# The prologue's modulation rows partly on TensorE in one stretch with the first norm, and a reordered mLSTM stage

### Which function is being tuned?

```python
c_act = jax.nn.silu(c)
for layer in range(DEPTH):                                   # 2 layers
    mod = (c_act @ ada_w[layer] + ada_b[layer]).reshape(bsz, N_SUB, 3, D_MODEL)[:, :, :, None, :]

    def modulate(t, sub):                                    # scale is row 1, shift is row 0
        return rms_norm(t, norm_g[layer, sub]) * (1.0 + mod[:, sub, 1]) + mod[:, sub, 0]

    h = modulate(x, 0)
    x = x + HALF_STEP * (1.0 + mod[:, 0, 2]) * swiglu(h, ...)
    h = modulate(x, 1)
    ...                                                      # hybrid mixer in layer 0, mlstm_block in layer 1

def mlstm_block(h, w_up, conv_w, conv_b, wq, wk, wv, w_gates, b_gates, norm_g, skip, w_down):
    xm, z = jnp.split(h @ w_up, 2, axis=-1)
    xc = jax.nn.silu(causal_conv(xm, conv_w, conv_b))
    q, k, v = block_diag_linear(xc, wq), block_diag_linear(xc, wk), block_diag_linear(xm, wv)
    gates = q @ w_gates[:2048] + k @ w_gates[2048:4096] + v @ w_gates[4096:] + b_gates
    hh = mlstm_chunkwise(heads(q), heads(k), heads(v), i_pre, f_pre)     # decays, scores, numerator / denominator
    hh = head_layer_norm(hh, norm_g) + skip * xc
    return (hh * jax.nn.silu(z)) @ w_down
```

### What was edited?

The prologue's block is gone, and a new kind of first norm, `FirstModulated`, takes its place. The residual is loaded ahead of the modulation groups, the scale's groups ahead of the shift's, each group in a piece of three tiles and a piece of one. Of groups 2, 3 and 0 VectorE takes five of eight blocks and TensorE multiplies the other three as `c_act` column times 128x512 block into a row in PSUM; group 1 is VectorE's whole. The sum of VectorE's part goes into the same row by one more matmul, ScalarE copies the row, and TensorE turns it into columns. The reciprocal of the norm's root is taken between groups 0 and 1, and the direct products of group 0 come before the matmuls that lay the root out as a row. In the mLSTM stage the last SiLU comes ahead of the copies of the folded weights, the gates wait for each SiLU by itself, the first head's last two score blocks come after the decay columns and row, the first head's `centred` comes after the gate rows, and each head's last `normed` comes after the weighting of its last score blocks. Several semaphores are shared between both ends.

```diff
@@ first_block removed; FirstModulated added @@
+class FirstModulated(Modulated):
+    OWN = {2: 5, 3: 5, 0: 5, 1: 8}
+    SCALE, SHIFT = (2, 3), (0, 1)
+    PIECES = [(2, 0, 3), (2, 3, 1), (3, 0, 3), (3, 3, 1), (0, 0, 3), (0, 3, 1), (1, 0, 3), (1, 3, 1)]
+    ROW_BANK, COLUMNS_BANK = (6, 7, 2, 3), (4, 0)
+    def __init__(self, K, gain, scale, shift, first):
+        K.sq_parts = None
+        super().__init__(K, gain, scale, shift)
+        self.first = first
...
+        self.steps = 0
+        self.begin()
...
+    def by_dve(self, dve, group):
+        K, v = self.K, self.K.nc.vector
+        self.arrived(dve, group, 0)
+        for k in range(self.OWN[group]):
+            if k == 2 * ADA_TILES - 2:
+                self.arrived(dve, group, k // 2)
+            block = self.ada[group][:, k // 2, (k % 2) * S:(k % 2 + 1) * S]
+            if k == 0:
+                ins = v.tensor_scalar(self.acc[:, group], block, K.c_act[:, k:k + 1], None, ALU.mult)
+            else:
+                dve.wait_ge(K.ada_step.sem, self.steps)
+                ins = v.scalar_tensor_tensor(self.acc[:, group], block, K.c_act[:, k:k + 1], self.acc[:, group], ALU.mult, ALU.add)
+            ins.then_inc(K.ada_step.sem, 1)
+            self.steps += 1
+    def row_mm(self, pe, group):
+        self.direct_mm(pe, group)
+        self.sum_mm(pe, group)
+    def direct_mm(self, pe, group):
+        K, mm = self.K, self.K.nc.tensor.matmul
+        row = K.ps[self.ROW_BANK[group]][0:1, :]
+        for k in range(self.OWN[group], 2 * ADA_TILES):
+            if k == self.OWN[group] or k % 2 == 0:
+                self.arrived(pe, group, k // 2)
+            mm(row, K.c_act[:, k:k + 1], self.ada[group][:, k // 2, (k % 2) * S:(k % 2 + 1) * S], start=k == self.OWN[group], stop=False)
+    def sum_mm(self, pe, group):
+        K, mm = self.K, self.K.nc.tensor.matmul
+        row = K.ps[self.ROW_BANK[group]][0:1, :]
+        order = (*self.SCALE, *self.SHIFT)
+        pe.wait_ge(K.ada_step.sem, sum(self.OWN[g] for g in order[:order.index(group) + 1]))
+        mm(row, K.ones[:, 0:1], self.acc[:, group], start=self.OWN[group] == 2 * ADA_TILES, stop=True).then_inc(K.ada_mm.sem, 1)
+    def row_act(self, act, group):
+        K = self.K
+        act.wait_ge(K.ada_mm.sem, {2: 1, 3: 2, 0: 4, 1: 5}[group])
+        K.nc.scalar.activation(self.rows[0:1, group, :], K.ps[self.ROW_BANK[group]][0:1, :], ACT.Copy).then_inc(K.ada_turned.sem, 1)
+    def columns(self, pe, bank, groups, copied):
+        K = self.K
+        for n, group in enumerate(groups):
+            pe.wait_ge(K.ada_turned.sem, copied + n)
+            for m in range(4):
+                last = K.nc.tensor.matmul(K.ps[bank][:, 4 * n + m:4 * n + m + 1], self.rows[0:1, group, m * P:(m + 1) * P], K.ones[0:1, 0:1],
+                                          start=n == 0 and m == 0, stop=True, skip_group_check=True)
+        last.then_inc(K.ada_mm.sem, 1)
+    def biased(self, dve, bank, group, n):
+        K = self.K
+        at = 4 * group
+        ada_b = K.cols_at["ada_b"][0] + at
+        dve.wait_ge(K.ada_mm.sem, n)
+        K.nc.vector.tensor_tensor(K.mods[:, at:at + 8], K.ps[bank][:, 0:8], K.cols[:, ada_b:ada_b + 8], ALU.add).then_inc(K.ada_out.sem, 1)
+    def begin(self):
+        K, nc, dram, tiny, squares = self.K, self.K.nc, self.K.dram, self.tiny, self.squares
+        K.sq_added.base = PRIMED
+        with one_block(K) as block:
+            @block.sync
+            def _(sp):
+                sp.dma_start(K.cols[:], dram["cols"]).then_inc(K.inputs_then_gates_loaded, 16)
+                sp.dma_start(K.consts[:], dram["consts"]).then_inc(K.inputs_then_gates_loaded, 16)
+                sp.dma_start(K.x[:], dram["x"]).then_inc(K.x_then_qk_loaded, 16)
+                for n, (g, t, c) in enumerate(self.PIECES):
+                    if n == len(self.PIECES) - 1:
+                        for j in range(2):
+                            load_tile(K, sp, self.first[0], self.first[1], j, j, None)
+                    if n >= 5:
+                        sp.wait_ge(K.ada_up_loaded[n % 5], 16)
+                    sp.dma_start(self.ada[g][:, t:t + c, :], dram["ada"][ADA_TILES * g + t:ADA_TILES * g + t + c].rearrange("t p n -> p t n")).then_inc(K.ada_up_loaded[n % 5], 16)
+                for j in range(2, RING):
+                    load_tile(K, sp, self.first[0], self.first[1], j, j, None)
+            @block.scalar
+            def _(act):
+                act.wait_ge(K.inputs_then_gates_loaded, 32)
+                nc.scalar.activation(K.c_act[:], K.cols[:, K.cols_at["c"][0]:K.cols_at["c"][0] + 16], ACT.Silu).then_inc(K.silu_done.sem, 1)
+                nc.scalar.activation(tiny[:, 4:5], K.consts[:, 0:1], ACT.Copy).then_inc(K.hi_done.sem, PRIMED)
+                root_table(K, act)
+                act.wait_ge(K.x_then_qk_loaded, 16)
+                for c in range(DC):
+                    squares.by_act(act, K.x[:, c:c + 1, :], c, c % 2)
+            @block.gpsimd
+            def _(pool):
+                nc.gpsimd.memset(tiny[:, 7:8], 0.0).then_inc(K.sq_added.sem, PRIMED)
...
+                for group in (*self.SCALE, self.SHIFT[0]):
+                    self.by_dve(dve, group)
+            @block.tensor
+            def _(pe):
+                pe.wait_ge(K.inputs_then_gates_loaded, 32)
+                pe.wait_ge(K.silu_done.sem, 1)
+                for group in self.SCALE:
+                    self.row_mm(pe, group)
...
+    def pe(self, pe):
+        K = self.K
+        self.sums_pe(pe)
+        self.direct_mm(pe, self.SHIFT[0])
+        self.row_of_roots(pe)
+        self.columns(pe, self.COLUMNS_BANK[0], self.SCALE, 1)
+        self.sum_mm(pe, self.SHIFT[0])
+        self.sum_mm(pe, self.SHIFT[1])
+        self.columns(pe, self.COLUMNS_BANK[1], self.SHIFT, 3)
+    def act(self, act, second_weights):
+        K = self.K
+        for group in self.SCALE:
+            self.row_act(act, group)
+        self.rms_act(act)
+        self.row_act(act, self.SHIFT[0])
+        split_hi(K, act, self.first[1], 0, 0, 0)
+        self.row_act(act, self.SHIFT[1])
+        second_weights()
+        act.wait_ge(K.ada_out.sem, 3)
+        for c in range(DC):
+            act.wait_ge(K.scaled.sem, K.scaled(c + 1))
+            K.nc.scalar.activation(K.h_hi[:, c, :], K.t[:, c, :], ACT.Identity, bias=self.shift[:, c:c + 1]).then_inc(K.h_hi_done.sem, 1)
+    def dve(self, dve, second_weights):
+        K, v = self.K, self.K.nc.vector
+        self.rms_dve(dve)
+        self.by_dve(dve, self.SHIFT[1])
+        self.biased(dve, self.COLUMNS_BANK[0], self.SCALE[0], 3)
+        dve.wait_ge(K.ada_out.sem, 2)
+        v.scalar_tensor_tensor(K.gain[:], self.scale, 1.0, self.gain, ALU.add, ALU.mult).then_inc(K.x_written.sem, 1)
+        split_lo(K, dve, self.first[1], 0, 0, 0)
+        second_weights()
+        dve.wait_ge(K.x_written.sem, K.x_written(1))
+        dve.wait_ge(K.rms_row.sem, K.rms_row(1))
+        for c in range(DC):
+            v.scalar_tensor_tensor(K.t[:, c, :], K.x[:, c, :], K.gain[:, c:c + 1], K.ps[self.ROW][:], ALU.mult, ALU.mult).then_inc(K.scaled.sem, 1)
+            if c == 1:
+                self.biased(dve, self.COLUMNS_BANK[1], self.SHIFT[0], 6)
+        for c in range(DC):
+            dve.wait_ge(K.h_hi_done.sem, K.h_hi_done(c + 1))
+            v.scalar_tensor_tensor(K.h_lo[:, c, :], K.t[:, c, :], self.shift[:, c:c + 1], K.h_hi[:, c, :].bitcast(F32),
+                                   ALU.add, ALU.subtract).then_inc(K.h_ready.sem, 1)
...
@@ -1703,17 +1808,17 @@
 
     def pe_last(self, pe):
         K, M = self.K, self.M
-        pe.wait_ge(self.qk_loaded, 16)
+        pe.wait_ge(self.qk_loaded, 16 + 16)
         for c in range(MLC):
             last = K.nc.tensor.matmul(K.ps[4 + c // HC][:, c % HC * P:(c % HC + 1) * P], M.wqk[:, c, 1, :], M.wqk[:, c, 0, :], start=True, stop=True)
         last.then_inc(self.fold_mm, 1)
 
     def act_last(self, act):
         K, M = self.K, self.M
+        self.silu(act, MLC)
         act.wait_ge(self.fold_mm, 1)
         for n in range(ML_H):
-            K.nc.scalar.activation(M.fold[:, n * HC:(n + 1) * HC, :], K.ps[4 + n][:].rearrange("p (c k) -> p c k", c=HC), ACT.Copy)
-        self.silu(act, MLC)
+            K.nc.scalar.activation(M.fold[:, n * HC:(n + 1) * HC, :], K.ps[4 + n][:].rearrange("p (c k) -> p c k", c=HC), ACT.Copy).then_inc(self.folded, 1)
 
 
 ML_SOFTPLUS = 12 + LOG1P_TERMS
@@ -1768,10 +1873,10 @@
         @block.tensor
         def _(pe):
             def gates():
-                pe.wait_ge(M.rest_loaded, 32)
+                pe.wait_ge(M.rest_loaded, 16 + 32)
                 pe.wait_ge(*M.through_ready)
-                pe.wait_ge(M.silu_done, 1 + MLC)
                 for c in range(MLC):
+                    pe.wait_ge(M.silu_done, c + 2)
                     for n, src in enumerate((xc[c], xm[:, c, ML_LEAD:])):
                         g, k = (2 * c + n) % 4, 2 * c + n
```

(97 more changed lines are left out.)

### What does the profiler show before the change?

How to read it: one execution, slowest core, us unless ns; L and a number is a source line. 1 busy time by engine, 2 the same in 40 slices (tenths; PEclk the granted TensorE clock), 3 DMA queues, 4 the chain that set the end, 5 groups by cost and what they waited for, 6 DMA issues and landing times. The chain is left out here.

```text
span 3615.3 us, 56099 instructions
## 1 busy us (share of the span) xinstructions
PE 3454.3 (96%) x22350; PEld 2800.3 (77%) x22350; DVE 1989.3 (55%) x2781; ACT 1182.0 (33%) x1728; POOL 365.1 (10%) x264
## 2 busy tenths in 40 slices
PE   5999999999999999998999999999988999999998
PEld 4888777878888788876678788877767887878886
DVE  6665566847664666564443433255666773454243
ACT  2222245423222322232242322233334543233231
POOL 1000003410000000010100000130103330010000
PEclk9999999999999999999999999999989999989999
DMA  5555322135554455421022223222210002223332
GB/s 221 198 187 190 118 76 76 47 99 183 189 199 152 158 198 203 154 85 53 1 98 94 84 96 107 90 81 86 63 43 6 7 7 66 93 65 99 93 95 74
DMA packets 103699, 382.72 MB, mean 106 GB/s; under 512 B 11360, under 2 KB 15072, under 8 KB 103136
## 3 DMA queue, kind: packets, MB, share of 16 engines
q1 hardware_dynamic: 103520, 380.15, 31.4%
HBM read 378.01 MB, written 2.10 MB: 105 GB/s over the span
## 5 line engine op out<-in xcount | busy, mean ns | idle before, releaser
L399 PE MATMUL bank<-h_hi,w_hi 128*128 128x512 f32 x2616 | 1031.2, 394 | 21.4 <-DVE w_lo L244 18.7
L400 PE MATMUL bank<-h_lo,w_hi 128*128 128x512 f32 x2616 | 1021.5, 390 | 0.0
L401 PE MATMUL bank<-h_hi,w_lo 128*128 128x512 f32 x2616 | 1021.4, 390 | 0.0
L244 DVE TENSOR_TENSOR w_lo<-w_raw,w_hi 128x1024 fp32r<-128x1024 f32 (+2 forms) x480 | 647.9, 1350 | 512.0 <-ACT w_hi L238 502.1
L238 ACT ACTIVATE w_hi<-w_raw 128x1024 fp32r<-128x1024 f32 (+2 forms) x480 | 526.5, 1097 | 377.2 <-PE bank L401 283.5
L399 PEld LDWEIGHTS bank<-h_hi,w_hi 128*128 128x128 f32 x2616 | 493.0, 188 | 139.1 <-DVE w_lo L244 23.0
L401 PEld LDWEIGHTS bank<-h_hi,w_lo 128*128 128x128 f32 x2616 | 492.9, 188 | 104.3
L400 PEld LDWEIGHTS bank<-h_lo,w_hi 128*128 128x128 f32 x2616 | 493.2, 189 | 102.3 <-issue 1.9
L399 PE MATMUL bank<-f_gu_hi,w_hi 128*128 128x512 f32 x704 | 279.4, 397 | 0.0
L401 PE MATMUL bank<-f_gu_hi,w_lo 128*128 128x512 f32 x704 | 279.1, 396 | 0.0
L400 PE MATMUL bank<-f_gu_lo,w_hi 128*128 128x512 f32 x704 | 279.1, 396 | 0.0
(11 more groups left out here) (609 smaller groups left out, 4596.3 us busy)
## 6 DMA issues: line engine op xcount, KB each, us to landing
ada_tiles<-in_ada SPq DMA_DIRECT2D x180, 512.0 KB, 4.2
w_raw<-in_gu SPq DMA_DIRECT2D x176, 512.0 KB, 4.4
w_raw<-in_dn SPq DMA_DIRECT2D x64, 704.0 KB, 4.2
w_raw<-in_w_ff SPq DMA_DIRECT2D x64, 512.0 KB, 3.6
w_raw<-in_w_hyb SPq DMA_DIRECT2D x36, 512.0 KB, 3.4
w_raw<-in_w_rkv SPq DMA_DIRECT2D x24, 512.0 KB, 3.5
w_raw<-in_w_attn SPq DMA_DIRECT2D x20, 512.0 KB, 3.6
ada_up<-in_ada SPq DMA_DIRECT2D x4, 2048.0 KB, 18.1
```

Of the source, the lines that this page charges most:

```text
L244: K.nc.vector.tensor_tensor(K.w_lo[:, half, 0:kb * P], K.w_raw[:, slot, 0:kb * P], K.w_hi[:, half, 0:kb * P].bitcast(F32), ALU.subtract).t ...
L399: nc.tensor.matmul(K.ps[bank][:], wh, hi, start=start, stop=False)
L400: nc.tensor.matmul(K.ps[bank][:], wh, lo, start=False, stop=False)
L401: last_mm = nc.tensor.matmul(K.ps[bank][:], wl, hi, start=False, stop=stop)
```

### What were the times without the change?

| what | value |
|---|---|
| time, median of 3 runs | 3615.55 us |
| the profiled execution: its time, its span | 3617.8 us, 3615.3 us |
| TensorE matmul busy over the span | 3454.3 us (96%) |
| VectorE, ScalarE, GpSimd busy | 1989.3, 1182.0, 365.1 us |
| 0 to 54.50 us: TensorE, VectorE, ScalarE, GpSimd busy | 13.06, 33.61, 10.76, 11.72 us |
| 1655.50 to 1712.50 us: TensorE, VectorE busy | 47.83, 19.84 us |
| VectorE starts on the third group, after waiting for it to land | 25.94 us |
| granted TensorE clock in those two stretches | 1.00, 0.88 of full speed |

### Faster or slower?

The edit hardly moved the run time (-0.46%).

The changed kernel took 3599.54 us (median of 5 runs, 3592.08 to 3600.63), the kernel before 3613.2 us beside it (3612.35 to 3617.68). The ratio is 0.9954 with a 95% interval of 0.9940 to 0.9969, so the gain is 16.6 us of 3615, between 11 and 22; the two medians lie 13.7 us apart. The forecast of 3597 us, range 3590 to 3604, held the total. Two of its inner steps were off, and they are the interesting part.

A forecast was written before the change was run, and what follows sets the result against it. TensorE sets the time nearly everywhere, so only its waits can give: 10.5 us in the prologue and 8 us in the mLSTM stage, together 18.5 us, so 3597 us, 8 times in 10 between 3590 and 3604.

The forecast's parts named there:

- The prologue: Ahead of the first projection matmul: that matmul comes near 44 us and not at 54.57 us, 10.5 us saved.
- the forecast's own road to a slower end: Prologue: low-clock row matmuls delay the root, late modulation loads stall first projections over 20 us; about 3625 us, slower 0.02.
- The waits of the mLSTM stage: mLSTM stage: TensorE's waits shrink by 2.8 us before the gates, 3.5 in the first head, some 2 in the others.
- the first head's size: First mLSTM head: decay columns come after two score blocks, about 3.5 us sooner, taking 3.5 us of the 5.0 us wait.
- one product moved behind the weighting: Other three mLSTM heads, waiting 4.0 us together: moving one 0.68 us product behind the weighting saves some 2 us.
- What the stage gains: mLSTM stage: the shorter waits sum to 8 us, counted in full as time saved.
- Nothing else should move: Rest of the kernel: no change in time outside the prologue's 10.5 us and the mLSTM stage's 8 us.

### Why was the prediction right in the total and wrong inside?

**The prologue: right.** I forecast the first projection matmul at 44 us, by VectorE's group 0 ending near 30.5 us, the norm's root near 31 and VectorE's last group near 37.5. Measured: 45.00 us, by 30.90, 32.22 and 38.36. That is 9.6 us earlier than the 54.57 us before, against 10.5 forecast, and it is the main cause of the measured gain: with the new prologue alone the kernel took 3610.3 us against 3617.9, 8.0 us less, and its head start was whole when the mLSTM stage began. The root came 1.2 us late, and VectorE idled 1.32 us for it. This is, in small, the forecast's own road to a slower end, in which the row matmuls run at the low clock and hold the squares' sums: the first three direct products took 1.76 us each (5.28 / 3) and the last three 0.91 (2.73 / 3), and the squares' sums started at 29.94 us though GpSimd had finished at 23.26. The slower products beside GpSimd had to be in the sum: 1.66 us each (6.65 / 4) while it added squares, 0.78 us (3.11 / 4) afterwards. By the Trainium skill, GPSIMD Engine Reference, section Specifications, GpSimd shares its SBUF interfaces with VectorE and contends with VectorE instructions that have two SBUF inputs; these products have two, and the trace agrees.

The prologue's 9.6 us need both of its main changes, the blocks moved to TensorE and the residual loaded first. What the removed block boundary gives by itself was not measured. With all eight blocks of each group on VectorE the first projection matmul came at 51.76 us; with the residual loaded after two groups, at 52.88 us. Either way the root's reciprocal came at 37.3 us and not 32.2, VectorE's last eight products stand behind it, and TensorE, with longer waits ahead, was slower: the last eight matmuls (in the trace, four in the program) of the squares' sums took 1.84 us in both and not 1.03.

**The waits of the mLSTM stage: right, but for the first head's size.** The forecast took off 2.8 us ahead of the gates, where TensorE waited for the last SiLU, 3.5 us in the first head, whose decay columns come after two score blocks and not four, and some 2 us in the other three, by one product moved behind the weighting. Measured: the 2.8 us are gone, the first head's wait fell from 5.0 to 2.2 us (2.8 us; the two blocks moved behind the columns last 2.88 us, so 3.5 was too much), and the others' from 4.0 to 2.3 us together. That is 7.3 us of the 8.3 forecast.

**What the stage gains: wrong.** The step that failed was to book these 8 us as time. The stage went from 160.75 to 157.12 us, 3.6 us; with the mLSTM moves alone it took 157.16 us, and the whole kernel 2.9 us less than before (between 0.4 more and 6.2 less). The missing part is TensorE's clock. A head's denominators, 20 one-column matmuls in the trace, and its numerators, the 32 behind them, take 11.1 us at a granted clock of 1.00 and 14.4 us at 0.76. Before, one head of the three behind the first was at 1.00; in the changed kernel none was. Over the four heads this stretch grew from 54.3 to 57.7 us, 3.4 of the 3.7 us by which the stage's gain falls short of the shorter waits. From the first head's numerators to the last head's the three heads took 102.1 us, against 100.0 before, though TensorE waited 1.7 us less in them. Putting the fourth normalised product back ahead of the weighting added those 1.7 us of wait and left the stage at 157.16 us: that move, forecast at 2 us, was worth nothing in the stage. (That kernel as a whole took 3607.58 us, 8.0 us more, most of it in code behind the stage that both share; its cause stays open.) By the Trainium skill, TensorE: Matmul & The Clock Gate, section HAM oscillation, waits for transfers in every round of a loop let the clock fall, so that each round starts slow. The traces agree in part; the waits here are short and for VectorE. With three unused matmuls put into each head's wait and among its one-column matmuls, three of four heads kept the full clock; the first, after a wait of 0.53 us, did not. And the length of the wait alone does not decide: before the change one head kept the full clock after a wait of 1.35 us, and in the changed kernel three lost it after 0.78 us.

**"Nothing else should move": wrong, too.** The stage's clock is not fixed by its code. With all blocks on VectorE in the prologue, the same mLSTM code with the same 0.78 us wait kept the full clock in heads 1 to 3 and took 147.45 us, 9.7 us less than in the changed kernel. In the profiled execution that paid for a prologue 6.8 us longer; the kernel took 3599.93 us in all. So a change that moved the stage by 5.8 us (its start from 1645.0 to 1650.8 us) was followed by a stage 9.7 us shorter. Two other kernels with the same code in the stage started it 7.9 us later (residual loaded after two groups) and 11.9 us later (old prologue), and there it took 157.12 and 157.16 us again, with the clock falling in every head. Each of these lengths is from one execution. The untraced ones may differ: the changed kernel took 3592.08 us at a mean granted clock of 0.978 and 3600.31 us, the profiled one, at 0.973. What decides whether the clock falls at a given wait was not found; that it hangs on when the stage starts is a guess, as no run moved the stage in time alone.

The total held in part by luck, because the errors partly cancel: 0.9 us less gain than forecast in the prologue and 4.4 less in the mLSTM stage, 1.1 us more up to that stage and 2.4 more behind it. All but the 4.4 are within the amounts by which code that several of the kernels share moved from one profile to the next. Measured alone, the two halves gained 8.0 and 2.9 us, 10.9 together and not 16.6; the intervals are too wide to say that they help each other.

### What carries over to other kernels?

Price a shorter wait in a TensorE-bound stage as a range: from nothing, if the clock still falls there, to more than the wait, if it stops falling; read the granted clock of the same stretch over several iterations first. When two engines and a chain in order share a prologue, find the item that everything stands behind (here the norm's root) and check that each part of a change moves it. For a gain under 1%, compare landmarks stage by stage beside the total, since unchanged code alone moved by 10.7 us between profiled executions.

### What did the runs show of the hardware?

- The same 20 one-column matmuls (in the trace) and the numerators behind them took 11.1 or 14.4 us with an equal wait of 0.78 us before them; which one it was differed between kernels with identical code there. Where the clock fell in a middle head, it cost 3.3 us, whether the wait had been 0.78 us or 1.35 (14.4 against 11.1 us in both).
- GpSimd beside VectorE more than doubled a 128x512 float32 `scalar_tensor_tensor` with two SBUF inputs, from 0.78 to 1.66 us, while GpSimd's seven additions took 10.5 us. A `tensor_scalar` with a single 128x512 input slowed too, from 0.48 to 1.25 us. With the residual loaded later, the same instructions of the first two groups, now without GpSimd beside them, took 0.78 and 0.49 us.
- The granted clock read 1.00 from 25 to 38 us with all blocks on VectorE, yet eight matmuls of the squares' sums took 1.87 us there, against 1.05 us for the same eight in the changed kernel: in the first microseconds the durations, not that column, tell the clock.
- Filling the waits with useless matmuls was no loss: twelve more 128x512 float32 matmuls of the program, and the stage was 2.0 us shorter.
